# Stick-breaking attention: weights kept local to a key block, output rescaled by a running product in place of carry matmuls

### What is the reference?

```python
def stick_breaking_attention(q, k, v):
    # A[t,s] = beta_ts * prod_{s<j<t} (1 - beta_tj), s < t.
    for i in range(S // BLOCK):
        z = einsum('bqhd,bkhd->bhqk', q[:, t0:t1], k[:, :t1]) * scale
        causal = s_pos < t_pos                       # strictly causal
        log_beta = log_sigmoid(z)
        log_keep = where(causal, log_sigmoid(-z), 0.0)   # log(1 - beta)
        # sum_{s<j<t} log(1 - beta_tj): reverse inclusive cumsum minus own term
        log_keep_after = cumsum(log_keep, axis=3, reverse=True) - log_keep
        weight = where(causal, exp(log_beta + log_keep_after), 0.0)
        outs.append(einsum('bhqk,bkhd->bqhd', weight, v[:, :t1]))
```

### What was edited?

The carry matmuls (negones) and the running bf16 sum go. The weights of a block hold only the products over later keys of the same block. V gets a 65th column of -1 for each head, so that the block's value matmul also gives minus the sum of its weights. That matmul writes into the block's own Z banks, and starts and ends there. VectorE multiplies its result, out of PSUM, by a running product per query (st) into a float32 tile that lies over the block's weights; the product's update (st plus the scaled 65th column) and the float32 accumulation into O in SBUF are each given to GpSimd or VectorE, as the scheduler chooses. The last block's accumulation writes the bf16 result. Bank 4 joins the banks of the projections and the lanes Y and F.

```diff
--- before.py
+++ after.py
@@ -64,12 +64,12 @@
 X_V = (S_A + 4096, S_A + 14336)
 X_W = S_A + 20480
 X_Q = (S_A + 26624, S_A + 28672)
-X_SACC = S_A + 30720
+X_O = S_A + 30720
 X_OS = S_A + 34816
 X_E = S_A + 36864
 X_SP = S_A + 45056
 X_WB = S_A + 49152
-S_Y = S_A + 53248
+S_Y = S_A + 53760
 Y_ND = S_Y
 Y_Q = S_Y + 16384
 Y_K = S_Y + 24576
@@ -606,7 +606,7 @@
             return ("dve", cdve(n, mode), [lambda e: e.tensor_copy(out=lz(out), in_=lz(in_))])
 
         def a_tt(eng, out, in0, in1, op, n, mode="ps"):
-            c = cpool(n) if eng == "pool" else cdve(n, mode)
+            c = (80 + 3.04 * n if mode == "f32" else cpool(n)) if eng == "pool" else cdve(n, mode)
             return (eng, c, [lambda e: e.tensor_tensor(out=lz(out), in0=lz(in0), in1=lz(in1), op=op)])
 
         def a_ts(eng, out, in0, s1, op0, n, mode="ps", s2=None, op1=None):
@@ -648,7 +648,7 @@
             return v[:, 2:3]
 
         ALLB = tuple(range(8))
-        YB = (5, 6, 7)
+        YB = (4, 5, 6, 7)
         BOOST = 0.05
         FSPAN = 1.0
         XSPAN = 1.0
@@ -707,8 +707,12 @@
             return T
 
         def lane_X(s, first_after):
+            def values(a):
+                return A16(X_V[a], 16 * 132).rearrange("p (b e c) -> p b e c", b=16, e=2)
+
             for a in range(2):
                 MEMSET("pool", A16(X_Q[a], 1024), 0.0, 1024)
+                MEMSET("pool", values(a)[:, :, :, 64:66], -1.0, 64)
             W = A16(X_W, 3072)
 
             def load(fc):
@@ -724,7 +728,7 @@
                 if c == 0 and fc >= 1:
                     load(fc)
                 K = A16(X_K[a], 2048)
-                V = A16(X_V[a], 2048).rearrange("p (b c) -> p b c", b=16)
+                V = values(a)
                 Q = A16(X_Q[c % 2], 1024).rearrange("p (e t) -> p e t", e=2)
                 tsl = slice(c * 512, (c + 1) * 512)
                 Tq = qkv_tile(tsl, W[:, 0:1024], 8, aft)
@@ -736,8 +740,9 @@
                 Tk = qkv_tile(tsl, W[:, 1024:2048], 8, aft)
                 R.add([a_dcp(K[:, tsl], lambda: ps(Tk), 512), a_cp(K[:, tsl], lambda: ps(Tk), 512)], r=[Tk], w=[K[:, tsl]])
                 Tv = v_tile(W[:, 2048:3072], [slice(c * 512 + j * 128, c * 512 + (j + 1) * 128) for j in range(4)], aft)
-                vo = V[:, 4 * c:4 * c + 4, :]
-                R.add([a_dcp(vo.rearrange("p b c -> p (b c)"), lambda: ps(Tv), 512), a_cp(vo.rearrange("p b c -> p (b c)"), lambda: ps(Tv), 512)], r=[Tv], w=[vo])
+                vo = V[:, 4 * c:4 * c + 4, :, 0:64]
+                vp = (lambda: ps(Tv).rearrange("p (b e c) -> p b e c", b=4, e=2))
+                R.add([a_dcp(vo, vp, 512), a_cp(vo, vp, 512)], r=[Tv], w=[vo])
                 R.boost = BOOST
                 return K, V, Q
 
@@ -747,8 +752,11 @@
             for ui, (fc, c) in enumerate(units):
                 K, V, Q = cur
                 top = 4 * c + 3
-                KO = Tile((4,))
-                prev = None
+                O = A32(X_O + (ui % 2) * 2048, 512)
+                st = A32(X_V[0] + 5376 + (ui % 2) * 256, 8).rearrange("p (b e) -> p b e", e=2)
+                ot = A16(X_V[ui % 2] + 4224, 512)
+                MEMSET("pool", O, 0.0, 512)
+                MEMSET("pool", st, 1.0, 8)
                 for kb in range(top, -1, -1):
                     if kb == max(0, top - 4) and ui + 1 < len(units):
                         cur = project(*units[ui + 1])
@@ -773,41 +781,37 @@
                     ACT(Ev, zv, AF.Exp, 2 * n, r=[Z], w=[Ev])
                     SPt = A16(X_SP + (p % 2) * 2048, 1024).rearrange("p (e t) -> p e t", e=2)
                     ACT(SPt[:, :, lo:512], Ev, AF.Ln, 2 * n, r=[Ev], w=[SPt[:, :, lo:512]], bias=1.0)
-                    SA = [A16(X_SACC + q * 2048, 1024).rearrange("p (e t) -> p e t", e=2) for q in range(2)]
-                    so, sn = SA[p % 2], SA[(p + 1) % 2]
                     mms = []
                     for e in range(2):
-                        mms.append(((lambda Z=Z, e=e, lo=lo: ps(Z)[:, e * 512 + lo:(e + 1) * 512]), negTri, SPt[:, e, lo:512], False, prev is None))
-                        if prev is not None:
-                            mms.append(((lambda Z=Z, e=e, plo=plo: ps(Z)[:, e * 512 + plo:(e + 1) * 512]), negones, so[:, e, plo:512], False, True))
-                    rd = [SPt[:, :, lo:512]]
-                    if prev is not None:
-                        rd.append(so[:, :, plo:512])
-                    PE(mms, r=rd, w=[Z])
-                    if kb > 0:
-                        if j >= 0:
-                            R.add([a_dcp(sn[:, :, lo:lo + 128], SPt[:, :, lo:lo + 128], 256, "cp"),
-                                   ("pool", 500, [lambda e, o=sn[:, :, lo:lo + 128], i=SPt[:, :, lo:lo + 128]: e.tensor_copy(out=o, in_=i)])],
-                                  r=[SPt[:, :, lo:lo + 128]], w=[sn[:, :, lo:lo + 128]])
-                        if prev is not None:
-                            R.add([a_tt("dve", sn[:, :, plo:512], so[:, :, plo:512], SPt[:, :, plo:512], ALU.add, 2 * (512 - plo), "bf")],
-                                  r=[so[:, :, plo:512], SPt[:, :, plo:512]], w=[sn[:, :, plo:512]])
-                    WBt = A16(X_WB + (p % 2) * 2048, 1024).rearrange("p (e t) -> p e t", e=2)
+                        mms.append(((lambda Z=Z, e=e, lo=lo: ps(Z)[:, e * 512 + lo:(e + 1) * 512]), negTri, SPt[:, e, lo:512], False, True))
+                    PE(mms, r=[SPt[:, :, lo:512]], w=[Z])
+                    WBt = A16(X_WB + (p % 2) * 2304, 1024).rearrange("p (e t) -> p e t", e=2)
                     ACT(WBt[:, :, lo:512], zv, AF.Exp, 2 * n, r=[Z], w=[WBt[:, :, lo:512]])
+                    b0 = lo // 128
+                    nq = 4 - b0
                     mms = []
-                    for b in range(lo // 128, 4):
-                        for e in range(2):
-                            mms.append(((lambda KO=KO, k=64 * (2 * b + e): ps(KO)[:, k:k + 64]), WBt[:, e, 128 * b:128 * b + 128], V[:, kb, 64 * e:64 * e + 64],
-                                        kb == top and e == 0, kb == 0 and b == 3 and e == 1))
-                    PE(mms, r=[V[:, kb, :], WBt[:, :, lo:512]], w=[KO])
-                    prev = p
+                    for e in range(2):
+                        for b in range(b0, 4):
+                            mms.append(((lambda Z=Z, k=512 * e + 65 * b: ps(Z)[:, k:k + 65]), WBt[:, e, 128 * b:128 * b + 128], V[:, kb, e, 0:65], True, True))
+                    PE(mms, r=[V[:, kb, :, :], WBt[:, :, lo:512]], w=[Z])
+                    pv = (lambda Z=Z, b0=b0: ps(Z).rearrange("p (e t) -> p e t", e=2)[:, :, 65 * b0:260].rearrange("p e (b d) -> p e b d", d=65))
+                    tmp = A32(X_WB + (p % 2) * 2304, 520)
+                    tb = tmp.rearrange("p (b e d) -> p b e d", b=4, e=2)[:, b0:4, :, :]
+                    sv = st[:, b0:4, :]
+                    R.add([a_tt("dve", tb.rearrange("p b e d -> p e b d"), pv, sv.rearrange("p b e -> p e b").unsqueeze(3).broadcast_to([128, 2, nq, 65]), ALU.mult, 130 * nq)],
+                          r=[Z, sv], w=[tmp[:, 130 * b0:520]])
+                    R.add([a_tt("pool", sv, sv, tb[:, :, :, 64], ALU.add, 2 * nq), a_tt("dve", sv, sv, tb[:, :, :, 64], ALU.add, 2 * nq, "f32")],
+                          r=[tmp[:, 130 * b0:520], sv], w=[sv])
+                    dst = O if kb > 0 else ot
+                    q4 = (lambda x, lo=lo: x[:, lo:512].rearrange("p (b e d) -> p b e d", e=2, d=64))
+                    R.add([a_tt("pool", q4(dst), q4(O), tb[:, :, :, 0:64], ALU.add, 128 * nq, "f32"),
+                           a_tt("dve", q4(dst), q4(O), tb[:, :, :, 0:64], ALU.add, 128 * nq, "f32")],
+                          r=[O[:, lo:512], tmp[:, 130 * b0:520]], w=[dst[:, lo:512]])
                 o = A16(X_OS + (ui % 2) * 1024, 512)
-                ot = A16(X_V[ui % 2] + 4096, 512)
-                R.add([a_dcp(ot, lambda KO=KO: ps(KO), 512), a_cp(ot, lambda KO=KO: ps(KO), 512)], r=[KO], w=[ot])
                 TO = Tile(YB)
                 TRS([((lambda TO=TO, b=b: ps(TO).bitcast(BF16)[:, 128 * b:128 * b + 128]), ot[:, 128 * b:128 * b + 128]) for b in range(4)], r=[ot], w=[TO])
-                tv = (lambda TO=TO: ps(TO).bitcast(BF16)[:, 0:512])
-                R.add([a_dcp(o, tv, 512), a_cp(o, tv, 512)], r=[TO], w=[o])
+                tq = (lambda TO=TO: ps(TO).bitcast(BF16)[:, 0:512])
+                R.add([a_dcp(o, tq, 512), a_cp(o, tq, 512)], r=[TO], w=[o])
                 ospill(s, c, fc, o, f"xo{ui % 2}")
             R.boost = 0.0
```

### What does the profiler show before the change?

The page is one execution under the profiler, slowest core; times in us unless marked ns, Lnnn a source line. Parts: engine busy times, 40 slices in busy tenths (PEclk is TensorE's granted clock), DMA queues, the critical chain, the costliest instruction groups (busy, mean ns, idle before and its releaser), DMA issues.

```text
span 5386.0 us, 89339 instructions; the slowest of 8 cores (5360.7 to 5386.0 us)
## 1 busy us (share of the span) xinstructions
PE 5200.2 (97%) x33992; PEld 2677.6 (50%) x33992; DVE 2721.9 (51%) x4094; ACT 2892.9 (54%) x4266; POOL 622.6 (12%) x1356
## 2 busy tenths in 40 slices
PE   6999899999999999999999999999999999999999
PEld 3455444445555544444555554444455555444444
DVE  4577644433466655343356665444245676534332
ACT  5888832224877763222587865333178787422121
POOL 2122210100011211000001111101000012100000
PEclk8999999999999999999999999999999999999999
DMA  7455487766234466667423437776742353855342
GB/s 154 83 99 98 93 226 241 219 214 178 71 81 129 124 199 228 218 221 236 127 74 88 145 105 241 231 232 197 222 104 75 92 148 124 291 185 181 139 164 98
DMA packets 359978, 858.09 MB, mean 159 GB/s; under 512 B 163984, under 2 KB 184464, under 8 KB 313872
## 3 DMA queue, kind: packets, MB, share of 16 engines
q1 hardware_dynamic: 336384, 779.75, 45.0%
q0 software_dynamic: 23184, 72.62, 8.6%
HBM read 789.61 MB, written 163.58 MB: 177 GB/s over the span
## 4 chain that ended last, share of the span: by engine, by line
PE 86%; ACT 7%; DVE 3%; DMA 2%; issue 1%; POOL 1%; SPq 0%; POOLq 0%; ACTq 0%; DVEq 0%
PE ps L583 84%; ACT arena L599 7%; DVE arena L610 2%; PE ps L592 1%; DMA oall<-arena 1%; DMA arena<-wallbf 1%; ACT arena L603 1%; POOL arena L647 0%; POOL arena L610 0%; DVE arena L618 0%; DMA arena<-x 0%; POOL arena L645 0%; DVE arena L606 0%; DMA out<-arena 0%; DVE arena L615 0%
## 5 line engine op out<-in xcount | busy, mean ns | idle before, releaser
L583 PE MATMUL ps<-arena 128*128 128x512 bf16 (+4 forms) x32648 | 5143.5, 318 | 139.3 <-ACT arena L599 59.9
L583 PEld LDWEIGHTS ps<-arena 128*128 128x128 bf16 x32648 | 2597.3, 100 | 2614.6 <-issue 388.7
L599 ACT ACTIVATE arena<-ps 128x1024 f32<-128x1024 f32 (+6 forms) x2384 | 1713.3, 758 | 1607.5 <-PE ps L583 1515.6
L610 DVE TENSOR_TENSOR arena<-arena 128x1024 bf16<-128x1024 bf16 (+7 forms) x1134 | 761.3, 675 | 297.1 <-ACT arena L599 268.9
L599 ACT ACTIVATE arena<-arena 128x1024 bf16<-128x1024 f32 (+5 forms) x936 | 829.9, 898 | 101.6 <-PE ps L592 61.0
L610 DVE TENSOR_TENSOR arena<-arena,ps 128x512 bf16<-128x512 f32 (+1 forms) x480 | 379.7, 791 | 866.3 <-PE ps L583 865.6
L610 DVE TENSOR_TENSOR arena<-ps,arena 128x512 bf16<-128x512 f32 (+2 forms) x872 | 657.4, 770 | 298.9 <-PE ps L583 132.7
L599 ACT ACTIVATE arena<-ps,arena 128x512 f32<-128x512 f32 x384 | 263.2, 687 | 618.3 <-PE ps L583 616.8
L618 DVE SCALAR_TENSOR_TENSOR arena<-arena,ps 128x512 f32<-128x512 f32 x384 | 263.3, 687 | 430.2 <-PE ps L583 229.7
L606 DVE CAST arena<-ps 128x512 bf16<-128x512 f32 (+1 forms) x341 | 193.0, 566 | 228.2 <-PE ps L583 223.9
L645 POOL TENSOR_SCALAR arena<-arena 128x1 f32<-128x1 f32 x264 | 64.4, 244 | 2040.1 <-ACT arena L599 2035.1
(11 more groups left out here) (16 smaller groups left out, 367.6 us busy)
## 6 DMA issues: line engine op xcount, KB each, us to landing
arena<-wallbf SPq DMA_DIRECT2D x209, 1024.0 KB, 6.2
arena<-wallbf SPq DMA_DIRECT2D x128, 1088.0 KB, 7.0
arena<-x SPq DMA_DIRECT2D x128, 512.0 KB, 6.6
out<-arena SPq DMA_DIRECT2D x128, 512.0 KB, 3.5
arena<-cf SPq DMA_DIRECT2D x192, 256.0 KB, 3.6
arena<-ftall SPq DMA_DIRECT2D x96, 384.0 KB, 3.8
ftall<-arena SPq DMA_DIRECT2D x264, 128.0 KB, 5.3
arena<-out SPq DMA_DIRECT2D x64, 512.0 KB, 4.9
```

The costliest lines, as they stand in the source:

```text
L583: return e.matmul(out(), lhsT=lhsT, rhs=rhs, start=start, stop=stop, skip_group_check=True)
L599: return R.add([("act", cact(n), [lambda e: e.activation(out=lz(out), in_=lz(in_), func=func, **kw)])], r=r, w=w, fence=fence)
L610: return (eng, c, [lambda e: e.tensor_tensor(out=lz(out), in0=lz(in0), in1=lz(in1), op=op)])
```

### How long did it take before?

| | |
|---|---|
| time, median of 3 | 5407.29 us (5396.81 to 5602.7) |
| profiled execution, its own time | 5387.74 us |
| its span, slowest core | 5386.0 us (cores 5360.7 to 5386.0) |
| TensorE matmul busy | 5200.2 us, 97% |
| TensorE weight load busy | 2677.6 us, 50% |
| VectorE busy | 2721.9 us, 51% |
| ScalarE busy | 2892.9 us, 54% |
| GpSimd busy | 622.6 us, 12% |
| chain that ended last | TensorE 86%, ScalarE 7%, VectorE 3%, DMA 2% |

### What was predicted before the run?

TensorE was taken to set the attention stages' time, except in sequence 0, where it has gaps. Of about 210 us removed, 35 to 40 kept per filled sequence and about 20 in the first made 135 us: 5270 us, range 5180 to 5390.

### What happened to the run time?

Faster: a run takes 0.79% less time than it did.

| | before | after |
|---|---|---|
| time, median of the comparison | 5409.9 us | 5364.38 us |
| ratio, 95% interval | | 0.9921 [0.9898, 0.9945] |
| span of the slowest core, profiled | 5386.0 us | 5362.5 us |
| granted TensorE clock, that core | 0.995 | 0.971 |

What follows compares the result with a forecast made beforehand.

Steps and rivals of the forecast that it cites:

- 35 to 40 of 52 us kept in each of the three filled sequences and about 20 in the first: Attention stages: expected share of the removed TensorE time that becomes gain, with a fourth bank helping a little; 135 us in sum.
- the term for what eats the saving: Lane X's blocks: score tiles held through value matmuls and multiply lengthen one block's chain from about 5.2 to 6.7 us.
- the held score tiles would bring the block's chain near to the time at hand: Lane X: two tiles give 3.4 us a block against about 4.1 us available (650 us, 160 blocks); near, with queueing.
- helping a little: Fourth PSUM bank for the other work: expected to help the saving a little, without a size of its own.
- The sum of the removed work: Carry matmuls over four sequences: 491,520 columns, or 960 matmuls of 512 at 0.2185 us, about 210 us of TensorE.
- The rival in which GpSimd's queue and the held tiles cost 320 us: Every block gains 1 us: 640 us over two tiles, 320 against 210 saved, ending about 5510 us; slower given 0.10.

### Why the change brought a fifth of what TensorE lost

**The main cause.** The removed matmuls were only in part what the attention stage waited for, and what the change put in their place lengthened the rest. In this stage lane X, the stick-breaking attention, goes block by block through three ScalarE passes of about 1.03 to 1.06 us and the steps between them, in two pairs of PSUM banks for the scores. After the change it is lane X, more than TensorE, that ends the stage: with one ScalarE pass taken out of every block and the same matmuls, the changed kernel became 112 us faster but the kernel before only 50, and the change was then worth 104 us in place of 43.

The 210 us of removed TensorE work divide so: about 84 did not come back even with the carry matmuls taken out and nothing put in (that kernel gained 126 us); about 83 went to what the change adds, net; 43 were kept (the interval of that figure is 30 to 55).

**Where it went, by sequence.** In sequence 0, which has no FFN work beside lane X, lane X's stretch became 19 us longer, 667 us; neither TensorE (busy 554 of them) nor ScalarE (524) is full there, and 80 us went when the ScalarE pass was taken out. In sequence 1 the stretch became 22 us shorter, 666 us. TensorE is still busy 597 of its first 620 us and sets the pace there; the rest is a lone end of lane X of 46 us, in whose steady part ScalarE is busy 22.61 of 23.68 us. So lane X sets the time in sequence 0 and in the lone ends, and TensorE still does in the shared part of a filled sequence.

**The step that failed** is "35 to 40 of 52 us kept in each of the three filled sequences and about 20 in the first", the term for what eats the saving. The prediction took 12 to 17 us off in a filled sequence, because one block's chain (the steps that it has to go through one after the other) would take 6.7 us, so 3.4 us a block with two score tiles, against 4.1 us at hand; for the float32 accumulation it took off nothing. With nothing added the first sequence gains 20 and the second 32 us, so the prediction's terms are about those of a kernel without additions. With the additions the second gained 22 us and the first lost 19. In the lone end two blocks take 7.9 us and not 6.7: ScalarE's passes, those of both blocks and of other lanes, fill that time, and the queue on ScalarE was left without a price.

**What the additions cost.** The prediction held that the held score tiles would bring the block's chain near to the time at hand. The mechanism is right and the price was too low: with three banks for the other lanes, holding the score banks through the value matmuls and the multiply costs 100 to 120 us. The prediction had the fourth bank "helping a little"; it is worth about as much, so that these two parts about cancel. Left are the float32 accumulation, 51 us by the run without it, and some 32 us (83 less 51) for the multiply and the rest, which no run isolates.

**What the rows before already said.** The prediction quoted sequence 0: TensorE busy 113.90 of 135 us, ScalarE 115.20. There TensorE was already waiting, so that removed work could come back only in part (20 us of 52 with nothing added), and every step added to a block could lengthen the stage.

**The sum of the removed work** was right in columns and price (0.2185 us a matmul). What it does not give is where the idle goes: TensorE's idle time grew by 86 us over the span, and its granted clock fell from 0.995 to 0.971. That the measured 5364 us lies inside the range of 5180 to 5390 us owes to the range's width: the gain was a third of the 135 us forecast.

**The clock.** At a stage's end TensorE ran at a granted clock of 0.59. With filler matmuls there the clock was 0.93 and the kernel no faster (0.9939 [0.9882, 0.9996] against 0.9921). So at the stage's end the half clock is a mark of the waits. Elsewhere, above all in sequence 0 (0.91 after, 0.97 before), it was not tested by itself.

**The order.** With lane X scheduled earlier its lone end went, its full-size blocks in sequence 1 took 606 us in place of 638, and the time stayed (5357.7 us, one execution), with 55 us of new waits of TensorE for the mixers' outputs at the changes of stage. That the order of the lanes plays no part is therefore not shown.

**The rival in which GpSimd's queue and the held tiles cost 320 us** named the right places. The hold costs 100 to 120 us alone, and the accumulation 51; a full-size accumulation took GpSimd 1.21 us, less than the 1.64 us that the prediction used.

**What stays open:** whether the length of a block's chain or ScalarE's load weighs more in lane X where other lanes run beside it. The pass that was taken out changes both. That the hold alone costs 100 to 120 us, with the same ScalarE passes, shows that the chain counts; in the lone ends it is ScalarE.

### What carries over to other kernels?

A busy share of 97% for one engine does not price the removal of its work: ask which engine or chain comes next, and by how much it lags, best in a stage where the engine already idles (here sequence 0) and at a stage's end, where one lane runs alone. When a result is written into a buffer that until then was free, count how long that buffer is now held; here that cost about as much as a whole extra PSUM bank gave. Before building the replacement, take the work out with nothing in its place: with the rest of the kernel as it is, that run tells how much of the removed work can come back (here 126 of 210 us).

### What did the runs show of the hardware?

With float32 accumulations running on GpSimd, two groups of VectorE's adds of two SBUF operands became slower at the same shape: 64x512 from 684 to 958 ns, 128x512 bf16 from 493 to 635 ns, while its multiply out of PSUM took 695 ns with and without them. In the changed kernel's trace those of the first group that overlap an add on GpSimd took 1356 ns (26 of 64) and the others 685 ns, those of the second 955 ns (53 of 132) and 420 ns. Not every shape shows it: adds of 128x512 f32 took 724 ns with such an overlap and 691 ns without. The Trainium skill, "GPSIMD Engine Reference", section "Specifications", says that GpSimd shares its SBUF interfaces with VectorE and contends with instructions that have two SBUF inputs; the first two groups agree.

The granted clock of TensorE fell to half, 1.2 of 2.4 GHz (0.50 over 23.68 us, 0.59 as a mean of the stage's last 46 us), in a stretch in which TensorE was still busy 32.53 of 46 us with 167 matmuls; it stood at 0.93 with filler matmuls in it (217). The Trainium skill, "TensorE: Matmul & The Clock Gate", section "What's actually happening", says that the throttled state is the default and activity releases it; both stretches agree.
